# Hybrid streaming encoder: another order of the VectorE and ScalarE work around the attention units

### What is the reference?

```python
def _layer(x, c, pos, l, ...):
    x = x + 0.5 * mod[:, 0, 2] * _swiglu(pre(x, 0), w_ff_up[l, 0], w_ff_down[l, 0])
    mix, k_new, v_new, s_new = _token_mix(pre(x, 1), pos, ...)
    x = x + mod[:, 1, 2] * mix
    x = x + 0.5 * mod[:, 2, 2] * _swiglu(pre(x, 2), w_ff_up[l, 1], w_ff_down[l, 1])

def _token_mix(h, pos, lambda_init, w_in, w_out, g_qk, w_lambda, g_sub, kv_past, s0):
    rq, rk, rv, rg, dq, dk, dv = jnp.split(h @ w_in, split_points, axis=-1)
    rq, rk = rotary(rq), rotary(rk) * RET_DK ** -0.5          # interleaved
    o_r, s_new = _retention(rq, rk, rv, s0)
    o_r = _rms_norm(o_r) * silu(rg)
    dq, dk = rotary(_rms_norm(dq, g)), rotary(_rms_norm(dk, g))
    p = softmax(q1 @ k1.T * scale) - lam * softmax(q2 @ k2.T * scale)   # block-causal mask
    o_d = _rms_norm(p @ v_all, g_sub) * (1.0 - lambda_init)
    return concat(o_r, o_d) @ w_out, dk, dv, s_new
```

### What was edited?

Two lists of a layer's attention part are put in another order; no instruction is added or taken away. On ScalarE the exponentials of unit 3 come behind the copies of turns 10 and 11. On VectorE `rope_ret(0)` comes ahead of `diff_sums(0)`, `rope_ret(1)` ahead of the split of weight step 10, and `diff_scale(0)` behind that split.

```diff
                 copy_probs(2)
                 split(l, S_IN + 10)
-                exps(3)
                 copy_turned(l, 10)
                 copy_turned(l, 11)
+                exps(3)
 
                 copy_out(9, rv_nat, copied)
                 copy_probs(3)
@@
                 maxima(2)
                 split(l, S_IN + 9)
                 combine(2)
+                rope_ret(0)
                 diff_sums(0)
-                rope_ret(0)
+
+                rope_ret(1)
+                split(l, S_IN + 10)
                 diff_scale(0)
-                split(l, S_IN + 10)
-                rope_ret(1)
                 maxima(3)
                 rope_ret(2)
                 combine(3)
```

### What does the profiler show before the change?

How to read it: one execution, slowest core, us unless ns; L and a number is a source line. 1 busy time by engine, 2 the same in 40 slices (tenths; PEclk the granted TensorE clock), 3 DMA queues, 4 the chain that set the end, 5 groups by cost and what they waited for, 6 DMA issues and landing times.

```text
span 1435.9 us, 23657 instructions
## 1 busy us (share of the span) xinstructions
PE 1382.9 (96%) x9537; PEld 1242.9 (87%) x9537; DVE 865.2 (60%) x1390; ACT 572.5 (40%) x972; POOL 399.2 (28%) x284
## 2 busy tenths in 40 slices
PE   4999999999998999999999999999999989999998
PEld 2899999977766999999999999999676789999997
DVE  2466565557665765556666755654676577666752
ACT  3343344234444543434334334432444444344421
POOL 1133233411201232333422332433020122333422
PEclk9899999999999999999999999999999999999999
DMA  9777787625421577776558767675343138455651
GB/s 315 254 246 242 225 268 230 210 88 179 149 81 59 156 246 230 239 225 191 144 153 264 235 218 240 192 203 176 139 137 117 60 96 264 119 151 151 183 161 38
DMA packets 322748, 261.12 MB, mean 182 GB/s; under 512 B 8192, under 2 KB 288336, under 8 KB 322512
## 3 DMA queue, kind: packets, MB, share of 16 engines
q1 hardware_dynamic: 321248, 255.15, 57.7%
q0 software_dynamic: 1392, 4.46, 1.0%
HBM read 255.12 MB, written 4.46 MB: 181 GB/s over the span
## 4 chain that ended last, share of the span: by engine, by line
PE 91%; DVE 3%; SPq 2%; ACT 1%; DVEq 1%; issue 1%; DMA 1%; ACTq 0%; POOL 0%
PE ps L573 23%; PE ps L575 22%; PE ps L574 22%; PE ps L740 5%; PE ps L599 4%; PE ps L741 4%; PE ps L745 4%; DVE w_lo L1282 1%; SPq L479 1%; SPq L458 1%; PE ps L652 1%; PE ps L651 1%; PE ps L656 1%; PE ps L697 1%; PE ps L765 1%
## 5 line engine op out<-in xcount | busy, mean ns | idle before, releaser
L1282 DVE TENSOR_TENSOR w_lo<-raw,w_hi 128x1024 fp32r<-128x1024 f32 (+3 forms) x304 | 475.3, 1605 | 74.8 <-ACT w_hi L1012 73.5
L573 PE MATMUL ps<-h_hi,w_hi 128*128 128x322 f32 x1344 | 423.2, 315 | 0.0
L575 PE MATMUL ps<-h_hi,w_lo 128*128 128x322 f32 x1344 | 417.6, 311 | 0.0
L574 PE MATMUL ps<-h_lo,w_hi 128*128 128x322 f32 x1344 | 416.6, 310 | 0.0
L1012 ACT ACTIVATE w_hi<-raw 128x1024 fp32r<-128x1024 f32 (+1 forms) x304 | 324.1, 1114 | 224.0 <-PE ps L575 184.4
L1750 POOL TENSOR_TENSOR w_lo<-raw,w_hi 128x512 fp32r<-128x512 f32 (+1 forms) x112 | 209.3, 1869 | 641.9 <-ACT w_hi L1012 641.9
L573 PEld LDWEIGHTS ps<-h_hi,w_hi 128*128 128x128 f32 x1344 | 253.2, 188 | 24.0 <-issue 24.0
L574 PEld LDWEIGHTS ps<-h_lo,w_hi 128*128 128x128 f32 x1344 | 254.3, 189 | 0.0
L575 PEld LDWEIGHTS ps<-h_hi,w_lo 128*128 128x128 f32 x1344 | 252.6, 188 | 0.0
L1077 ACT ACTIVATE t_buf<-t_buf,shift_w 128x256 f32<-128x256 f32 (+1 forms) x176 | 65.9, 421 | 414.4 <-DVE t_buf L1356 414.4
L573 PE MATMUL ps<-g_hi,w_hi 128*128 128x320 f32 x704 | 217.9, 310 | 0.0
(11 more groups left out here) (173 smaller groups left out, 1460.0 us busy)
## 6 DMA issues: line engine op xcount, KB each, us to landing
raw<-in_w_ff_up SPq DMA_DIRECT2D x176, 512.0 KB, 5.2
ada_raw<-in_w_ada SPq DMA_DIRECT2D x134, 512.0 KB, 6.6
raw<-in_w_ff_down SPq DMA_DIRECT2D x64, 704.0 KB, 6.3
raw<-in_w_in SPq DMA_DIRECT2D x48, 512.0 KB, 4.7
raw<-in_w_out SPq DMA_DIRECT2D x16, 512.0 KB, 4.1
first_raw<-in_w_ada SPq DMA_DIRECT2D x10, 512.0 KB, 8.1
out<-arena POOLq DMA_DIRECT2D x9, 256.0 KB, 3.2
arena<-in_cache_k SPq DMA_DIRECT2D x2, 1024.0 KB, 8.1
```

The costliest lines, as they stand in the source:

```text
L573: pe.matmul(out, hi, mhi, start=start, stop=False)
L574: pe.matmul(out, hi, mlo, start=False, stop=False)
L575: return pe.matmul(out, lo, mhi, start=False, stop=stop)
L1282: dve.tensor_tensor(w_lo[s % 2][:, cols], raw[s % 2][:, cols], w_hi[s % 2][:, cols], ALU.subtract)\
```

### How long did it take before?

| | |
|---|---|
| median of 3 runs | 1437.71 us (1437.2 to 1437.89) |
| profiled execution, its own time | 1437.71 us |
| its span in the trace | 1435.9 us |
| mean granted TensorE clock | 0.988 of full speed |
| TensorE busy | 1382.9 us (96%) |
| VectorE busy | 865.2 us (60%) |
| ScalarE busy | 572.5 us (40%) |
| GpSimd busy | 399.2 us (28%) |
| chain that ended last, by engine | TensorE 91%, VectorE 3%, ScalarE 1% |

### What was predicted before the run?

The prediction took TensorE as the limit around the change. Per layer -1.11 + 2.06 + 2.4 = +3.35 us, twice +6.7, made 1444.4 us, with a range of 1442.4 to 1446.2.

### Did it help?

The kernel now needs 1.0% more time.

The changed kernel takes 1453.18 us (1451.62 to 1453.81, 4 runs) against 1437.8 us (1437.2 to 1438.99, 4 runs) for the kernel before: ratio 1.0105, 95% interval 1.0094 to 1.0117. It is 15.4 us slower, where 6.7 us were forecast.

A forecast was written before the change was run, and what follows sets the result against it.

The forecast's parts named there:

- The other possibility: Scaling and unit 3's combination both reach TensorE in time, so only the gap before turn 11 goes: 1435.5 us; no separate chance.
- The gap before turn 11 closes: TensorE before turn 11: ScalarE's copy of turn 10 no longer waits behind unit 3's exponentials, minus 1.11 us per layer.
- The scaling of the first difference tile comes late: Before unit 2's weighing: scaling stands behind VectorE's split of step 10, so the weighing starts at 413.35, plus 2.06 us per layer.
- The exponentials of unit 3 come late for its transposes: Between turn 11 and unit 3's transposes: exponentials follow turn 11's copy, path 4.96 us against 2.56, plus 2.4 us per layer.
- Nothing else changes TensorE's pace: Rest of TensorE's work: nothing behind has a gap to give time back, TensorE stays dense through the projection; no further term.

### Why the prediction had the direction right and the size wrong

The forecast was 1444.4 us, 6.7 us slower; the kernel took 1453.2 us, 15.4 us slower. The main cause: the new order makes TensorE idle twice per layer, which costs 7.2 us in waits after the closed gap is taken off, and TensorE's granted clock falls to half behind such idle time, which costs about as much again. With the order unchanged and the two waits filled with unused matmuls the kernel took 1445.2 us instead of 1453.2. In the profiled executions, 13.9 us apart, 4.3 us of half clock lie right behind the first of the two waits, and a net 2.4 us elsewhere. The other possibility, both waits hidden and 1435.5 us, is out: both stand in the trace, in both layers.

**The gap before turn 11 closes, -1.11 us per layer: right.** Turns 10 and 11 are TensorE's transposes of retention queries and keys, which share one PSUM bank. The trace has -1.12 and -1.28 us from one to the other. ScalarE's copy of turn 10 no longer stands behind the exponentials of unit 3.

**The scaling of the first difference tile comes late, +2.06 us per layer: right.** The split of weight step 10 starts when ScalarE has made its high part, near 409.3 us; the scaling behind it ends at 412.7, and TensorE, there since 410.9 us, waited 2.02 us for it before the weighing of unit 2, and 2.01 us in layer 1. The rotation moved into VectorE's idle time ahead of the split gained nothing, as the split began no earlier for it.

**The exponentials of unit 3 come late for its transposes, +2.4 us per layer: right, slightly small.** It measured +2.72 and +2.73 us: turn 11 began at 422.54, the exponentials at 423.67, the combination at 425.74, the transposes at 427.82 us. The path from turn 11 took 5.28 us where I had added up 4.96. The hand-over from the combination (it ends at 427.38) to the transposes alone took 0.44 us, where I gave all hand-overs 0.2; it was 0.14 us where TensorE waited for the combination last of its three waits and was kept busy until then.

**Nothing else changes TensorE's pace: this is the step that failed.** The sum took all other work of TensorE at the durations of the kernel before, so it held 6.7 us of waits and no term for the clock. The stretch from the weighing of unit 2 to turn 10 has no new wait in it, and took 6.98 and 5.72 us instead of 4.20: the clock was granted at 0.50 (1.2 of 2.4 GHz) for part of it. That TensorE's array has these two levels, half when idle and full once it is kept busy, is what the Trainium skill says in "TensorE: Matmul & The Clock Gate", section "What's actually happening". The trace agrees, with 0.50 in the window from 416 to 420 us and 1.00 from 424 us on.

The kernel before carried a warning that I had not weighed. These are three of TensorE's own gaps in its trace, and the windows that hold them or what follows:

```profile
316.77 0.77 PE L740 MATMUL ps<-w_hi,h_hi 128*128 128x512 f32 x1 [3.46 <-ACT h_hi L1051]
458.11 0.38 PE L573 MATMUL ps<-mix_hi_b,w_hi 128*128 128x320 f32 x1 [1.50 <-DVE mix_lo_b L1651]
1152.18 0.41 PE L573 MATMUL ps<-mix_hi_b,w_hi 128*128 128x320 f32 x1 [1.50 <-DVE mix_lo_b L1651]
```

```profile
316.00:320.00 4.00, 3.23 (x8) 2.40 (x9) 3.58 (x12) 2.49 (x8) 0.00 (x0) 0.52 0.00 0
456.00:460.00 4.00, 2.50 (x19) 2.29 (x18) 2.58 (x9) 3.34 (x5) 0.00 (x0) 1.00 0.02 4
1152.00:1156.00 4.00, 3.82 (x16) 3.85 (x16) 3.77 (x14) 3.16 (x4) 1.00 (x1) 0.57 0.00 0
```

The clock is the third number from the end. It fell to half behind the gap of 3.46 us, stayed full around those of 1.11 us, and behind a gap of 1.50 us it stayed full in layer 0 and fell in layer 1. So a new gap of 2.0 us could not be taken as free of it, and a sum from these rows would have had to hold a fall as a chance.

That idleness is the cause, and not the reordered work, is shown by filling: with eight unused products in the first wait, which stayed as long, the clock was 1.00 behind it in both layers and the time fell from 1453.2 to 1446.2 us. With VectorE's new order alone, which has the first wait and not the second, the clock fell in both layers and the kernel took 1446.1 us, where its waits alone would give about 1440. With only the scaling put ahead of the split again, so that the first wait is gone and the second stays, it took 1443.9 us: this one call's place is worth 9.3 us of the 15.4, 4.2 of them as wait.

**The clock can fall behind the second wait too, but did not always.** With ScalarE's new order alone the wait was 2.60 us in both layers; the clock averaged 0.93 around it in layer 0 and 1.00 in layer 1. In the profiled execution of the changed kernel it fell behind the first wait and not behind the second, in both layers.

**What stays open.** Of the 13.9 us between the two profiled executions, 2.8 us are half clock in stages that the change does not touch: where layer 1's projection starts (behind a wait of 3.46 us that the kernel before has too, where its own fall is shorter) and in layer 1's w_out stage. Where layer 0's projection starts it is the other way, and the changed kernel is 1.3 us faster. In which of these places the clock falls, and for how long, differs between kernels, and the executions of one kernel spread: with the scaling put back and the second wait filled, two of seven took 1440.5 and 1440.8 us and five 1443.1 to 1444.1 us. That a shift of some microseconds moves where the clock falls fits this, but no run isolated it. Filling the second wait there brought 0.6 us in the median, less than the spread, so what that wait's falls cost on average is not settled either.

### What carries over to other kernels?

A wait that a reorder adds to a dense TensorE is to be priced twice: its length, and what the work behind it takes if the clock falls to half, here 1.5 to 3.0 us behind a wait of 2.0. The second price is a chance and not a certainty, and it is nothing where a later wait takes it up. Look in the trace of before for the granted clock behind its own gaps of various lengths before summing. Where a consumer far down another engine's list waits for a small operation (here 1.1 us of scaling), put that operation ahead of the large one whose start is fixed by a third engine, and move into the idle time only what nothing is waiting for. Neither half of this change paid by itself: VectorE's order alone made the kernel 0.5% slower, ScalarE's alone 0.4%.

### What did the runs show of the hardware that I had not expected?

- An idle gap of 2.0 us in TensorE's stream was followed by a granted clock of 0.50 in both layers, in the changed kernel and with VectorE's order alone; a gap of 1.11 us eight microseconds later left it at 1.00 in the kernel before; one of 1.50 us and one of 2.60 us did either, in one trace, from one layer to the next.
- 1.95 us of useless matmuls in a 2.0 us wait raised TensorE's work and lowered the kernel's time by 6 to 7 us.
- Half clock ahead of a wait for another engine cost nothing: in layer 0's w_out stage the wait shrank from 1.78 to 0.25 us.
